# Block 0 of x loaded alone, block 1's squares summed on GpSimd, v panels queued behind conv's fetches, 30 unread products

## Chip, cores and metric

The kernel runs on the 8 cores of one Trainium2 chip. Each core works on its own rows and exchanges nothing with the others. The metric is the device time of the slowest core in microseconds. It is 1182.79 us before the change, the median of 3 runs.

## The reference, cut to what matters

One decoder layer is computed for 8 prompts of 2048 tokens and 128 samples of 8 tokens. Every core gets one prompt and 16 samples, which is T = 2176 token columns of width D = 1024. Only the first third of the layer bears on the change:

```python
mod = silu(c) @ w_ada + b_ada               # shift and scale per sequence
h = rmsnorm(x, g_norm1) * (1 + sc1) + sh1
proj = h @ w_in + b_in                      # [u, v | ga, gb | gate logits]
glu = ga * sigmoid(gb)
cv = causal_depthwise_conv(glu, width 31)   # per channel, along the tokens
v = layernorm(gelu(v)); a = (u * mix(v)) @ w_pa
...                                         # merge, w_o, SwiGLU FFN, final rmsnorm
```

## The kernel before

Activations lie transposed: 128 channels on the partitions, 8 channel chunks (c = 0 to 7), tokens along the free axis. The tokens are cut into five blocks of 512, 512, 384, 384 and 384 columns (b = 0 to 4); block 4 holds the last 256 prompt tokens and the 128 sample tokens. Everything is written out by hand for each engine; an engine runs its list in order and waits on counting semaphores.

**The opening.** `piece(b, i)` loads a part of x's block b into `XS[b]`; blocks 0 and 1 come as four pieces of 512 KB each (two chunks a piece), the others as two of 768 KB. The pieces go over two hardware queues, that of SP (q1 in the profile) and that of ScalarE (q10). GpSimd's own queue (q0) loads and casts to bf16 the weights: `ADAW`, eight panels of shift and scale weights, and the ring `W` of eight panel slots, into which `load(n)` brings panel n and for which `free(n)` waits until the panel eight before is used up. ScalarE squares a chunk (`square`, tile `sqx`). For blocks 0 and 1 TensorE adds the squares over chunks and partitions in fp32 with a matrix of ones (`norm1_squares`). For blocks 2 to 4 GpSimd adds the eight chunks (`add_norm1`, tile `acx`, seven additions), and TensorE sums over partitions with one product (`norm1_sum`). Then ScalarE takes the root (`root1`), VectorE the reciprocal (`recip1`, 3.4 us) and the product with x (`scale1`, count `v_xr`), and ScalarE (block 0, `a_h`) or VectorE (block 1, `v_h`) applies scale and shift (`modulate`). The shift and scale of chunk c come from 16 small products of TensorE on ADAW's panel c (`shift_scale` on TensorE, count `pe_ad`) and two operations of VectorE (`shift_scale` there, count `v_mod`).

**Products of h.** The GLU projection is done in 40 units, n = 0 to 39; a unit is one chunk of output channels (j) by one block: 8 products into the bank of gb and 8 into that of ga. Units 0 to 3 (blocks 0 and 1, j = 0 and 1) are woven into the opening: `first_products(c)` does chunk c of units 0 and 1, `second_products(c)` the gb half of units 2 and 3. `keep_warm` issues products whose result nobody reads. Units 4 to 15 are of 512 columns; from unit 16 on they are of 384. ScalarE takes the sigmoid of gb, VectorE multiplies (`glu(n)`, tiles `stg` and `gf`). The tables `N1_*` say beside which unit the steps of blocks 2 to 4 are done; `bias_rows` prepares two rows for a later product on VectorE.

**Conv.** When chunk j of the GLU is complete, ScalarE stores it (`stage(j)`, `stg` to the DRAM tensor `xg`), and SP fetches it back in another order (`fetch(j)`, tile `x`, rows of 288 bytes) behind the two stores of `gf` before it. Conv on TensorE goes in 16 rounds; round 0 stands behind unit 31 and needs `fetch(0)`, round 2 needs `fetch(1)` and so on. `spread` builds the bands of taps (tile `tw`) from `TAPS`. The `v` panels are 8 to 11 of the ring; they are first used after unit 39.

## Time and profile before

| | us |
|---|---|
| runs | 1182.04, 1182.79, 1386.0 |
| profiled execution, time | 1182.05 |
| its span (slowest core, 0) | 1181.0 |
| spans of the other cores | 1175.3 to 1180.7 |
| TensorE busy on core 0 | 1126.8, 95% of the span |
| TensorE waits for ScalarE's squares, in total | 19.4 |
| TensorE waits for conv's fetch | 10.3 |

The time of an execution is about 1 us more than its span. TensorE works nearly without a gap from 60 us to the end, so the rows of interest lie in the first 170 us. In a timeline row the first number is the start, the second the length from the first start to the last end of a merged row, and the bracket holds the idle time before it and what ended it.

### The profile page before, as it was taken

To read this page: it belongs to the slowest core of one execution; us is meant where nothing else is said; L and a number is where in the kernel's file an instruction comes from. 1 tells how busy PE (TensorE), PEld (TensorE's weight loads), DVE (VectorE), ACT (ScalarE), POOL (GpSimd) and SP (SyncE) were. 2 spreads that over 40 slices of the span, in tenths; PEclk is the share of its full clock that TensorE was granted. 3 is DMA by queue.
4 is the path that set the end of the run, shared out by engine and by line. 5 is a ranking of instruction groups with operands and counts; after the bars stand their busy time and mean duration, and the time that the engine had idled before them with its cause. 6 is when DMAs were issued, how large, how long until landed. Compare 5 with 4: busy or idle time off the path is not lost.

```text
span 1181.0 us, 19922 instructions; the slowest of 8 cores (1175.3 to 1181.0 us)
## 1 busy us (share of the span) xinstructions
PE 1126.8 (95%) x7033; PEld 625.9 (53%) x7102; DVE 574.2 (49%) x1086; ACT 409.3 (35%) x670; POOL 226.6 (19%) x294
## 2 busy tenths in 40 slices
PE   3899969999999999999999999999999999999996
PEld 1344547555555555555554545555555555555455
DVE  0736837587884554344446865122233222222498
ACT  2357526443332555712124763111000111111333
POOL 2043100233653000011106600000000000000443
PEclk9899989999999999999999999999999999999998
DMA  9998285601512112256565041711222221111034
GB/s 214 175 221 157 52 197 133 132 20 40 92 25 37 36 37 36 63 152 102 98 135 150 1 72 34 117 26 25 40 49 47 52 36 25 25 26 26 1 143 161
DMA packets 44296, 94.79 MB, mean 80 GB/s; under 512 B 21508, under 2 KB 24836, under 8 KB 43272
## 3 DMA queue, kind: packets, MB, share of 16 engines
q0 software_dynamic: 14400, 51.39, 26.4%
q1 hardware_dynamic: 25768, 35.04, 9.8%
q10 hardware_dynamic: 4032, 7.08, 1.8%
q8 instruction: 60, 0.98, 0.3%
q14 instruction: 36, 0.29, 0.1%
HBM read 129.28 MB, written 17.04 MB: 124 GB/s over the span
## 4 chain that ended last, share of the span: by engine, by line
PE 85%; DMA 6%; DVE 3%; issue 3%; ACT 2%; SPq 0%; DVEq 0%; ACTq 0%
PE ps L376 78%; PE ps L536 5%; DMA xs<-xt 5%; DMA x<-xg 2%; PE ps L373 1%; DVE xs L986 1%; DVE x1b L989 1%; DVE xm L986 0%; PE ps L531 0%; ACT hT L767 0%; ACT L767 0%; DVE stg L989 0%; ACT h L767 0%; SPq L1568 0%; ACT sqx L767 0%
## 5 line engine op out<-in xcount | busy, mean ns | idle before, releaser
L376 PE MATMUL ps<-hT,W 128*128 128x384 bf16 (+1 forms) x1591 | 320.1, 349 | 6.9 <-ACT sig L767 1.7
L376 PE MATMUL ps<-h,W 128*128 128x384 bf16 (+1 forms) x1739 | 323.6, 347 | 1.9 <-DVE act L986 0.8
L376 PEld LDWEIGHTS ps<-h,W 128*128 128x128 bf16 x1760 | 171.7, 98 | 152.1 <-issue 1.8
L376 PEld LDWEIGHTS ps<-hT,W 128*128 128x128 bf16 x1618 | 154.6, 98 | 137.4 <-issue 13.4
L1411 POOL DMA_DIRECT2D W<-wp x90 | 49.2, 552 | 688.5 <-PE ps L376 687.2
L986 DVE TENSOR_TENSOR act<-ps,sg 128x384 bf16<-128x384 f32 (+1 forms) x110 | 67.1, 611 | 234.1 <-PE ps L376 230.7
L767 ACT ACTIVATE sg<-ps 128x384 f32<-128x384 f32 (+1 forms) x110 | 58.6, 533 | 323.8 <-PE ps L376 323.5
L376 PE MATMUL ps<-act,W 128*128 128x384 bf16 (+3 forms) x956 | 162.2, 330 | 0.7
L376 PEld LDWEIGHTS ps<-act,W 128*128 128x128 bf16 x968 | 91.1, 98 | 72.8 <-issue 2.0
L989 DVE SCALAR_TENSOR_TENSOR x1b<-ps,modT,x1b 128x512 f32<-128x512 f32 (+3 forms) x128 | 77.4, 608 | 92.5 <-PE ps L376 92.2
L767 ACT ACTIVATE sgt<-ps,vecT 128x384 bf16<-128x384 f32 (+1 forms) x80 | 49.4, 623 | 151.0 <-PE ps L376 118.0
L536 PE MATMUL ps<-W,hT 128*128 128x512 bf16 x272 | 64.3, 379 | 1.3 <-issue 1.3
L376 PE MATMUL ps<-S,W 128*128 128x384 bf16 (+1 forms) x320 | 65.4, 347 | 0.0
L376 PE MATMUL ps<-nB,W 128*128 128x384 bf16 (+1 forms) x320 | 65.4, 347 | 0.0
L989 DVE SCALAR_TENSOR_TENSOR SA<-ps,vecT,sgt 128x384 bf16<-128x384 f32 (+1 forms) x40 | 26.8, 670 | 72.1 <-PE ps L376 40.2
L989 DVE SCALAR_TENSOR_TENSOR stg<-ps,vecT,sig 128x512 bf16<-128x512 f32 (+3 forms) x48 | 40.1, 857 | 42.8 <-ACT sig L767 22.9
L376 PE MATMUL ps<-SA,W 128*128 128x384 bf16 (+1 forms) x320 | 59.6, 347 | 0.0
L989 DVE SCALAR_TENSOR_TENSOR ps<-ps,vecT,sgt 128x384 f32<-128x384 f32 (+1 forms) x40 | 27.1, 678 | 65.7 <-PE ps L376 59.0
L767 ACT ACTIVATE tw<-taps,mask 128x384 bf16<-128x384 bf16 x80 | 42.2, 602 | 33.6 <-PE ps L376 33.6
L767 ACT ACT_TABLE_LOAD x36 | 46.2, 1283 | 17.0 <-DMA vecT<-vecs 8.0
L376 PE MATMUL ps<-tw,x 128*128 128x128 bf16 (+1 forms) x512 | 38.6, 217 | 10.3 <-DMA x<-xg 10.3
L376 PEld LDWEIGHTS ps<-SA,W 128*128 128x128 bf16 x320 | 31.3, 98 | 28.7 <-issue 1.6
(124 smaller groups left out, 1054.8 us busy)
## 6 DMA issues: line engine op xcount, KB each, us to landing
W<-wp POOLq DMA_DIRECT2D x74, 512.0 KB, 9.2
W<-wp POOLq DMA_DIRECT2D x16, 352.0 KB, 4.2
xs<-xt SPq DMA_DIRECT2D x6, 768.0 KB, 15.2
xg<-stg ACTq DMA_DIRECT2D x8, 576.0 KB, 10.8
x<-xg SPq DMA_DIRECT2D x8, 576.0 KB, 9.9
x1b<-xt SPq DMA_DIRECT2D x3, 1536.0 KB, 17.9
adaw<-wada POOLq DMA_DIRECT2D x8, 512.0 KB, 34.2
x1b<-xt SPq DMA_DIRECT2D x2, 2048.0 KB, 17.9
```

Source lines behind the costliest of these rows:

```text
L373: return e.transpose(out, in_, ident32)
L376: return e.matmul(out, lhsT=lhsT, rhs=rhs, start=k == 0, stop=k == last)
L536: ins = e.matmul(o_, lhsT=hT[:, k, tt * 128:(tt + 1) * 128], rhs=wide(n)[:, k % 4, :], start=False, stop=k == KC - 1)
L767: return e.activation(out=out, in_=in_, func=func, **kw)
L986: return e.tensor_tensor(out=out, in0=in0, in1=in1, op=op)
L989: return e.scalar_tensor_tensor(out=out, in0=in0, scalar=scalar, in1=in1, op0=op0, op1=op1)
L1411: e.dma_start(out=WR[n % NRING][:, 0:w], in_=wp[n][:, 0:w]).then_inc(d_w[n % NRING], 16)
```

## The change

It does five things.

1. x block 0's pieces are the only ones of x at first: three on ScalarE's queue, one on SP's. SP issues its two pieces of block 1 once block 0's last piece has landed, ScalarE its two after the squares of block 0. GpSimd loads `ADAW` panel 0 ahead of `W` 0 and 1.
2. Block 1's squares are added on GpSimd (seven additions of 512 columns) and summed by one product; `modulate(0, 0)` stands between the squares of block 1. The products of chunk c are issued behind the small products of chunk c + 1, with six unread products ahead of the small products of chunks 2 to 5 and three ahead of 6 and 7 (30), where there were 7, 7 and 4 (18) ahead of chunk 6, of chunk 7, and of the last products.
3. The square tiles of blocks 2 to 4 go round seven slots (`sq_slot`, `sq_before`) instead of four. Blocks 3 and 4 get their eight squares in one go beside unit 10 and unit 14. The sums and roots of blocks 3 and 4, the scaling, the sample rows and `spread` stand one to three units later.
4. `TAPS` is loaded behind block 2's additions and a wait for block 4's first piece, and `bias_rows` moves from unit 24 to unit 7.
5. GpSimd waits for `fetch(3)` (`d_x16[3]`) before it loads panels 8 and on.

```diff
-N1_SUM = {2: 8, 3: 11, 4: 15}
+N1_SUM = {2: 8, 3: 12, 4: 17}
...
-SPREAD_AT = {21: 0, 22: 1}
+SPREAD_AT = {23: 0, 25: 1}
...
+    def sq_slot(i):
+        return i % 4 if i < 16 else (i - 16) % 7
+    def sq_before(i):
+        if i < 16:
+            return i - 4
+        return i - 7 if i >= 23 else i - 4 if i < 20 else -1
...
         norm1_squares(0)
         e.wait_ge(a_cT, 1)
         shift_scale(0)
-        norm1_squares(1)
-        shift_scale(1)
-        shift_scale(2)
-        for c in range(3, KC):
+        for c in range(1, KC):
             if c == KC - 1:
-                second_products(5)
-            if c >= 6:
-                keep_warm(7)
+                for k in (3, 4, 5):
+                    second_products(k)
+            if 2 <= c < 6:
+                keep_warm(5, 6)
+            elif c >= 6:
+                e.wait_ge(v_xr, 16)
+                keep_warm(6, 3)
             shift_scale(c)
-            for k in {3: (0, 1, 2), 4: (3,), 5: (4,), 6: (5,), 7: (6,)}[c]:
-                first_products(k)
-            for k in {5: (0, 1, 2), 6: (3, 4), 7: (6,)}.get(c, ()):
-                second_products(k)
-        keep_warm(4)
+            first_products(c - 1)
+            if c == 1:
+                norm1_sum(1)
+            if c == 6:
+                for k in (0, 1, 2):
+                    second_products(k)
+        second_products(6)
         first_products(7)
         second_products(7)
...
@@ ScalarE @@
-        for b in range(2):
-            piece(b, 1)
-            piece(b, 3)
+        for i in range(3):
+            piece(0, i)
...
         for c in range(KC):
+            square(0, c)
+        piece(1, 1)
+        piece(1, 3)
+        root1(0)
+        for c in range(KC):
+            square(1, c)
+            if c == 3:
+                modulate(0, 0)
+        root1(1)
+        for c in range(1, KC):
             modulate(0, c)
...
@@ VectorE @@
-            if n == 24:
+            if n == 7:
                 bias_rows()
...
@@ GpSimd @@
-        load(0)
-        load(1)
         for c in range(KC):
             e.dma_start(out=ADAW[:, c, :], in_=wada[:, c, :]).then_inc(d_ada[c], 16)
+            if c == 0:
+                load(0)
+                load(1)
...
+        add_norm1(1)
         e.wait_ge(pe_ad, 8)
...
+        add_norm1(2)
+        e.wait_ge(d_xs[4][0], 16)
         e.dma_start(out=TAPS.rearrange("p g t -> p (g t)"), in_=wtap).then_inc(d_taps, 16)
-        add_norm1(2)
         add_norm1(3)
...
+        e.wait_ge(d_x16[3], 16)
         for n in range(8, 16):
             free(n)
             load(n)
...
@@ SP @@
-        for b in range(2):
-            piece(b, 0)
-            piece(b, 2)
+        piece(0, 3)
+        e.wait_ge(d_xs[0][3], 16)
+        piece(1, 0)
+        piece(1, 2)
```

In the opening on TensorE the order before, from the last product of squares of block 0 on, is this (`sqx` holds squares, `ones` the matrix of ones, `cT` the activated conditioning vectors):

```order
L376 MATMUL ps<-cT_49,adaw_85 128x17 [waits a_cT,d_ada0]
L376 MATMUL ps<-cT_49,adaw_85 128x17 x15
L376 MATMUL ps<-sqx_35_77,ones_2_44 128x512 [waits a_sq1]
L376 MATMUL ps<-sqx_36_78,ones_2_44 128x512 [waits a_sq1]
L376 MATMUL ps<-sqx_37_79,ones_2_44 128x512 [waits a_sq1]
L376 MATMUL ps<-sqx_38_80,ones_2_44 128x512 [waits a_sq1]
L376 MATMUL ps<-sqx_35_77,ones_2_44 128x512 [waits a_sq1]
L376 MATMUL ps<-sqx_36_78,ones_2_44 128x512 [waits a_sq1]
L376 MATMUL ps<-sqx_37_79,ones_2_44 128x512 [waits a_sq1]
L376 MATMUL ps<-sqx_38_80,ones_2_44 128x512 [waits a_sq1]
L376 MATMUL ps<-cT_49,adaw_85 128x17 [waits d_ada1,v_mod]
```

The same place after the change (`acx` is GpSimd's sum; the row of x6 is unread):

```order
L386 MATMUL ps<-cT_49,adaw_88 128x17 [waits a_cT,d_ada0]
L386 MATMUL ps<-cT_49,adaw_88 128x17 x15
L386 MATMUL ps<-cT_49,adaw_88 128x17 [waits d_ada1,v_mod]
L386 MATMUL ps<-cT_49,adaw_88 128x17 x15
L386 MATMUL ps<-hT_71,W_21_63 128x512 [waits a_h,d_w0]
L386 MATMUL ps<-hT_71,W_22_64 128x512 [waits d_w1]
L386 MATMUL ps<-hT_71,W_21_63 128x512
L386 MATMUL ps<-hT_71,W_22_64 128x512
L386 MATMUL ps<-acx_43_85,ones_2_44 128x512 [waits p_ac1]
L386 MATMUL ps<-hT_71,W_21_63 128x512 x6
L386 MATMUL ps<-cT_49,adaw_88 128x17 [waits d_ada2,v_mod]
```

The eight products of squares are gone, and the small products of chunk 2 now stand behind the sum of block 1 and six unread products.

On GpSimd, around the load of the taps, before:

```order
L1411 DMA W_27_69<-wp 128x2048
L1411 DMA W_28_70<-wp 128x2048
L1488 DMA taps_105<-wtap 128x6144
L1460 TENSOR_TENSOR acx_39_81<-sqx_35_77,sqx_36_78 128x384 [waits a_sq1]
L1460 TENSOR_TENSOR acx_39_81<-acx_39_81,sqx_37_79 128x384 [waits a_sq1,p_ac1]
```

and after, at the end of block 2's additions:

```order
L1481 TENSOR_TENSOR acx_42_84<-acx_42_84,sqx_41_83 128x384 [waits a_sq1,p_ac1]
L1481 TENSOR_TENSOR acx_42_84<-acx_42_84,sqx_35_77 128x384 [waits a_sq1,p_ac1]
L1513 DMA taps_108<-wtap 128x6144 [waits d_xs4_0]
L1481 TENSOR_TENSOR acx_43_85<-sqx_36_78,sqx_37_79 128x384 [waits a_sq1,pe_ss1]
L1481 TENSOR_TENSOR acx_43_85<-acx_43_85,sqx_38_80 128x384 [waits a_sq1,p_ac1]
```

The taps now stand behind a wait for x, and block 3's additions stand behind the taps.

On GpSimd, ahead of the v panels, before:

```order
L1497 MEMSET x_59_101 128x128x2 [waits v_h,a_h]
L1500 AFFINE_SELECT WT_50<-wsf_73_115 128x512 [waits d_wsf]
L1502 AFFINE_SELECT wsf_74_116<-wsf_74_116 128x512
L1505 AFFINE_SELECT WTS_51<-wsf_74_116 128x512 [waits p_ws]
L1411 DMA W_21_63<-wp 128x2048 [waits pe_gb]
```

and after:

```order
L1521 MEMSET x_62_104 128x128x2 [waits v_h,a_h]
L1524 AFFINE_SELECT WT_50<-wsf_76_118 128x512 [waits d_wsf]
L1526 AFFINE_SELECT wsf_77_119<-wsf_77_119 128x512
L1529 AFFINE_SELECT WTS_51<-wsf_77_119 128x512 [waits p_ws]
L1432 DMA W_21_63<-wp 128x2048 [waits d_x16_3,pe_gb]
```

Panel 8 and what stands behind it now wait for the fourth fetch.

## Rows read from the trace of the kernel before

**Rows 1.** The page: TensorE's busy time over the whole span.

```profile
PE 1126.8 (95%) x7033; PEld 625.9 (53%) x7102; DVE 574.2 (49%) x1086; ACT 409.3 (35%) x670; POOL 226.6 (19%) x294
```

**Rows 2.** The waits of TensorE, 0 to 500 us: total, times, longest.

```profile
PE ps L376 <- ACT sqx L767: 19.4, 3, 16.2
PE ps L376 <- DMA x<-xg: 10.3, 1, 10.3
...
PE ps L376 <- ACT sig L767: 1.7, 2, 1.3
...
PE ps L376 <- DVE gf L989: 1.1, 1, 1.1
```

**Rows 3.** Timeline of TensorE in the opening and the first full units.

```profile
49.92 4.92 PE L376 MATMUL ps<-hT,W 128*128 128x512 bf16 x13 [0.42 <-DVE hT L992]
...
59.38 24.12 PE L376 MATMUL ps<-hT,W 128*128 128x512 bf16 x109
```

**Rows 4.** Timeline of VectorE: block 1's reciprocal, first four scalings, and modulations.

```profile
40.25 3.35 DVE L1040 RECIPROCAL ps<-ps 128x512 f32<-128x512 f32 x1
...
43.77 2.47 DVE L986 TENSOR_TENSOR xs<-ps,xs 128x512 f32<-128x512 f32 x4
...
49.24 2.82 DVE L992 TENSOR_SCALAR hT<-xs,modT 128x512 bf16<-128x512 f32 x6
```

**Rows 5.** DMA queues: packets, MB, share; 0:10 (two), 10:16, 34:40, 56:60 us.

```profile
q10 hardware_dynamic: 306, 1.12, 44.7%
q1 hardware_dynamic: 335, 0.35, 16.2%
...
q10 hardware_dynamic: 129, 0.49, 23.8%
...
q0 software_dynamic: 278, 1.01, 102.6%
...
q1 hardware_dynamic: 201, 1.14, 85.1%
```

**Rows 6.** Timeline of ScalarE: the second half of block 0's squares, and block 4's.

```profile
22.18 2.19 ACT L767 ACTIVATE sqx<-xs 128x512 f32<-128x512 f32 x4 [4.52 <-DMA xs<-xt]
...
98.33 1.76 ACT L767 ACTIVATE sqx<-xs 128x384 f32<-128x384 f32 x4 [0.62 <-DMA xs<-xt]
```

**Rows 7.** Timeline of GpSimd: six of block 2's seven additions.

```profile
74.38 6.72 POOL L1460 TENSOR_TENSOR acx<-acx,sqx 128x384 f32<-128x384 f32 x6
```

**Rows 8.** DMA queue of SP, 76:80 us, beside GpSimd's.

```profile
q1 hardware_dynamic: 116, 0.61, 49.2%
```

**Rows 9.** Timeline of VectorE: one unit's product, and first and last operation of bias_rows.

```profile
76.77 1.15 DVE L989 SCALAR_TENSOR_TENSOR stg<-ps,vecT,sig 128x512 bf16<-128x512 f32 x1 [2.30 <-PE ps L376]
...
137.52 0.13 DVE L1011 TENSOR_SCALAR negm<-ident 2x1 f32<-2x1 f32 x1
...
140.52 1.27 DVE L989 SCALAR_TENSOR_TENSOR BR<-brt,negm,brf 2x1024 bf16<-2x1024 bf16 x1
```

**Rows 10.** Issues of DMAs ahead of conv: GpSimd's fourth v panel, SP's first two fetches.

```profile
145.28 0.53 POOL L1411 DMA_DIRECT2D W<-wp  x1 [2.04 <-PE ps L376]
...
143.75 0.64 SPq L1593 DMA_DIRECT2D x<-xg  x1
...
154.78 5.91 SPq L1593 DMA_DIRECT2D x<-xg  x1
```

**Rows 11.** DMA queues in 155:160 us (two rows) and 160:165 us.

```profile
q0 software_dynamic: 151, 0.54, 63.3%
...
q1 hardware_dynamic: 163, 0.05, 7.6%
...
q1 hardware_dynamic: 3503, 1.00, 94.7%
```

**Rows 12.** Timeline of TensorE: the first 24 products of conv rounds 0 and 1.

```profile
165.40 2.72 PE L376 MATMUL ps<-tw,x 128*128 128x128 bf16 x24 [10.27 <-DMA x<-xg]
...
172.29 1.50 PE L376 MATMUL ps<-tw,x 128*128 128x128 bf16 x24
```

More of the change, by code:

```diff
@@ L234, in build @@
     XS = [at(f"xs{b}", [128, KC, BLK[b][1]], F32, OFF_RD + (0, 16384, 32768, 0, 16384)[b]) for b in range(NST)]
-    SQ1 = [at(f"sqx{i}", [128, 512], F32, OFF_S + i * 2048) for i in range(4)]
+    SQ1 = [at(f"sqx{i}", [128, 512], F32, OFF_S + i * 2048 if i < 4 else OFF_RC + 28672 + (i - 4) * 2048) for i in range(7)]
     AC1 = [at(f"acx{i}", [128, 512], F32, OFF_S + 8192 + i * 2048) for i in range(2)]
@@ L401, in norm1_squares @@
                 e.wait_ge(a_sq1, KC * b + c + 1)
-                mm(bank(N1_BANK[b]), ones32, SQ1[c % 4], c, KC - 1).then_inc(pe_ss1, 1)
+                mm(bank(N1_BANK[b]), ones32, SQ1[sq_slot(KC * b + c)], c, KC - 1).then_inc(pe_ss1, 1)
         def norm1_sum(b):
             w = BLK[b][1]
-            e.wait_ge(p_ac1, 7 * (b - 1))
-            e.wait_ge(a_sig, 4)
-            e.wait_ge(v_glu, 4)
+            e.wait_ge(p_ac1, 7 * b)
+            if b >= 2:
+                e.wait_ge(a_sig, 4)
+                e.wait_ge(v_glu, 4)
             mm(bank(N1_BANK[b])[:, 0:w], ones32, AC1[b % 2][:, 0:w], 0, 0).then_inc(pe_ss1, 1)
@@ L429, in second_products, with keep_warm @@
                     ins.then_inc(pe_gb, 1)
-        def keep_warm(times):
-            e.wait_ge(v_xr, 16)
+        def keep_warm(bk, times):
             for i in range(times):
-                mm(bank(6), cols(N_GLU)[:, 0, 0:128], hT[:, 0, 0:512], 0, 0)
+                mm(bank(bk), cols(N_GLU)[:, 0, 0:128], hT[:, 0, 0:512], 0, 0)
         e.wait_ge(v_one, 1)
@@ L807, in act_program @@
         e.wait_ge(v_const, 2)
-        for b in range(2):
-            for c in range(KC):
-                square(b, c)
-            root1(b)
         for c in range(KC):
+            square(0, c)
[8 more added lines that the diff above has]
+        for c in range(1, KC):
             modulate(0, c)
@@ L853, in act_program @@
             act(SIG[n % 2][:, 0:w], bank(glu_banks(n)[0])[:, 0:w], AF.Sigmoid, bias=vcol(j, R_BIN + 3)).then_inc(a_sig, 1)
-            for b in range(2, NST):
-                if n in N1_SQUARE[b]:
-                    for c in range(4):
-                        square(b, 4 * N1_SQUARE[b].index(n) + c)
+            if n in N1_SQUARE:
+                b, c0, c1 = N1_SQUARE[n]
+                for c in range(c0, c1):
+                    square(b, c)
             if n - 1 in N1_SCALE:
@@ L1132, in dve_program @@
         shift_scale(5)
-        for c in range(6):
+        for c in range(4):
             modulate(1, c)
-        for c in (6, 7):
-            shift_scale(c)
+        shift_scale(6)
+        for c in range(4, 7):
             modulate(1, c)
+        shift_scale(7)
+        modulate(1, 7)
         for n in range(NG):
             glu(n)
-            if n == 24:
+            if n == 7:
                 bias_rows()
@@ L1568, in piece @@
             e.dma_start(out=XS[b][:, n * i:n * i + n, :].rearrange("p k t -> p (k t)"), in_=xt[:, l0:l0 + n * w]).then_inc(d_xs[b][i], 16)
-        for b in range(2):
-            piece(b, 0)
-            piece(b, 2)
+        piece(0, 3)
+        e.wait_ge(d_xs[0][3], 16)
+        piece(1, 0)
+        piece(1, 2)
         e.wait_ge(d_w[3], 16)
```

37 lines of the change are left out of this document (19 added, 18 removed).

## The prediction

> **What bounds the kernel now.** The busy line of the page comes first: TensorE works 1126.8 of 1181.0 us [rows 1], so only its gaps and what it does needlessly can be won. Its waits [rows 2] give the gaps that the change touches: 19.4 us for ScalarE's squares, all before 30 us, while x is still on its way; 10.3 us in one piece for conv's first fetch; 1.7 and 1.1 us in the units between. The rest of the list is below 3 us. Then the timeline: TensorE's opening ends with row 59.38, from which on it never stops for long [rows 3]. So there are three places with a price of their own: the opening up to the start of unit 4, units 4 to 31, and the start of conv. What is won at one of them is kept, since from 170 us on TensorE waits for nothing outside the chain of its own engines.
>
> Unit 4 starts at 66.3 us before: at 59.38 there are 32 products left of the opening (4 and 2 of chunk 6, 4 unread, 4 and 2 of chunk 7, 16 of ga for units 2 and 3), and 109 of them take 24.12 us, thus 0.216 us apiece at the upper level (2.4 GHz). A unit of 512 columns is 16 of them, 3.45 us; one of 384 takes 2.6.
>
> **Opening, the data.** GpSimd's queue alone moves 1.01 MB in 6 us, at all 16 engines' time (34:40), and a panel is 0.52 MB written, so a panel costs 3.1 us; SP's queue alone moves 1.14 MB in 4 us [rows 5]. Twelve panels and 4.2 MB of x are 37 + 15 us whatever the order: the whole still ends at about 55, and ADAW's last panel at 49. The change only says who comes first.
>
> Block 0: before, SP's queue carried the small constants (0.15 MB) and two pieces (1.05 MB), of which the second was squared at 22.18 [rows 6]. Now ScalarE's queue carries three pieces, 1.57 MB. It had moved 1.12 MB at 10 us and then 0.49 in 6 [rows 5], so it is through at 15.5, and with the 1.5 us by which the landing lagged in the same sum for SP's queue, at 17.0. Four squares (2.2), the last fp32 product (0.9), table load and root (2.0), reciprocal (3.4): block 0's factors are ready at 25.6 instead of 32.1.
>
> Block 1: its pieces now start at 16 to 17 (SP) and 20 (ScalarE, behind the squares), and share the engines with GpSimd's queue. At 0.08 MB/us for a queue among three and 0.11 among two the last piece lands at 33.5 (an estimate from these rows; 30 to 38 are possible). Then GpSimd: an addition of 384 columns takes 1.12 us [rows 7], one of 512 by its width 1.4 to 1.5. The last follows the last square at 34.7 and ends at 37, the product on TensorE at 38 to 39. Before, the eight products of squares ended at 38.0. So block 1 is not earlier at all; the lead of block 0 is spent.
>
> **Opening, the chain behind it.** VectorE's list asks for the shift of chunk 2 ahead of block 1's reciprocal, and the small products of chunk 2 stand on TensorE behind the sum and six unread products (1.3 us, or 2.6 if TensorE is at its lower level after waiting from 31 to 37). With 0.6 to 1.1 for the small products and 0.5 for VectorE the reciprocal starts at 42.6 instead of 40.25 [rows 4]. From there: 3.35, two groups of four scalings at 2.47, three pairs of small operations at 0.3, four modulations at 0.47, one pair, three modulations: 55.6. Before, the same point needed 49.24 + 2.82, 52.1 [rows 4]; so VectorE is 3.5 late. But TensorE was behind VectorE there: 13 products took 4.92 us, 0.38 apiece, which is the lower level of 1.2 GHz for most of them [rows 3], and 18 unread ones lay in its path, 14 of them behind the last scaling. Now three unread, small products of chunk 7 (57.2), VectorE and ScalarE for chunk 7 (58.6), 22 products (4.75): unit 4 at 63.4. That is **2.9 us earlier**. The bounds: 62.3 if TensorE is at the upper level throughout and block 1 comes as early as it did (4.0 won); 69 if block 1 lands 5 us later (3 lost). I take 2.9: the chain is made of rows, the landing lies in the middle. The 30 unread products cost nothing as such: 24 stand in steps of 2.7 us of VectorE's chain, of which TensorE's own work fills 1.5. Where VectorE is not the slower one, each is 0.22 or 0.43 us.
>
> **Units 4 to 31.** The 1.7 us for `sig` come where block 4's data landed at 98.2 (the squares of row 98.33 [rows 6] had waited for it) and where the root and its two table loads fell among short units and modulations. The data now has a lead and the root of block 4 is alone beside unit 18: both go. The 1.1 us for `gf` come from `bias_rows`, 137.52 to 141.8 on VectorE [rows 9], which goes from unit 24 to unit 7. There VectorE idles 2.3 us a unit [rows 9]; 2.0 of the 4.3 us hang over, and the bank that it has to give back is wanted 3.3 us later. Free. New is block 3: eight squares beside unit 10, the first addition 1.7 us after its gb half, seven additions in 7.9 [rows 7], 9.6; the product that waits for them stands behind unit 12, 8.6 after that half: **1.0 us of waiting**. Block 4 has 10.4 and waits for nothing. Sum: 2.8 - 1.0 = **1.8 us won**. The new wait of GpSimd for block 4's first piece stands ahead of block 3's additions, which could begin at 88.1. SP's queue must have moved 3.9 MB by then; about 0.85 by 58.5, then 0.15 MB/us beside GpSimd's queue [rows 8]: 79 to 80, and with a lag as at the last piece 82 to 86. The taps' 0.6 us of issue fit in as well. Free, but by 2 us only.
>
> **Conv.** Unit 31 ends at 150.4 (155.1 - 4.7). The first fetch is issued at 143.75 before, and lands at 164.9, though SP's queue moved 3503 packets in 160:165. In 155:160 it moved 163, GpSimd's 151 [rows 11]: as long as GpSimd's queue has panels (the fourth issued at 145.28 [rows 10]) the fetch's 288 bytes get a turn against 4 KB, one for one. The second fetch was issued only at 154.78 [rows 10], when its stored chunk was through the same crowd. With the panels behind fetch 3 only ScalarE's four stores are beside it, some 5 us of engine time. `bias_rows` is away too, so the second `gf` store ahead of the fetch goes 3 us sooner: fetch 0 is issued at about 138 and lands by 146, 4 us before it is needed. The wait of **10.3 us goes**, and with it the lower level behind it: 24 products took 2.72 instead of 1.50 [rows 12], 1.2 us, and the 24 small ones and 16 panel products behind them about 0.8 more by the same ratio: **2.0**. What is late next? Fetch 3 at about 152, then four panels in 12.4 us, 165 to 167, needed at 195. Between them lie the loads of panels 12 and 13, stores of samples, fetches 4 and 5, needed after 200. Bounds: 12.3 at best; 0 if something other than the panels holds the fetch.
>
> The Trainium skill ("DMA: Bandwidth & Descriptors", Queues, rings and completion order) says that an engine changes queues only after a whole packet of some 9 to 17 descriptors. By that a fetch of 2048 short rows, 128 an engine, would need 8 to 14 turns and would not have been starved by panels at all; the start of conv would then keep most of its wait, as in the second rival. The row shows one for one, so I go by the row.
>
> **Sum.** 2.9 + 1.8 + 12.3 = 17.0 us. 1182.05 (the profiled execution) - 17.0 = 1165.0, and the median is 0.7 above that execution: **1166 us**, 1.4% less. The other cores run the same program on as much data, so the slowest of them should move with core 0.
>
> **Rivals.** (1) The opening wins nothing or loses up to 3 us: block 1's last piece lands at 38 or later, since three queues share the engines just then, or TensorE stays at the lower level through the unread products. For it: the seven additions make a serial chain where TensorE had kept up; against it: nothing on VectorE's side is longer. 1169 to 1172. (2) The fetch is held by the stores and by SP's own order, not by the panels. For it: SP issued the second fetch 11 us after the first. Against it: 160:165 and the packet counts. 6 to 10 us of the wait stay: 1173 to 1178. (3) Slower: block 4's first piece lands late, and GpSimd stands before it with block 3's additions behind. TensorE then waits at unit 12, one us for each after 87.5, with 2 us more for the lower level. The last piece came at 98.2 before; at that time it costs 13 us, at 103 it eats up the gain, and 24 us more, to be over 2% slower, would need data at 126. Against it: less lies ahead of it now, the taps being behind. 1167 to 1190. (4) More than forecast: the opening's steps all at the upper level and block 1 in at 30 give 3 us more, 1161 to 1163; 2% would take 24 us, more than all gaps named here hold.
>
> **How the numbers follow.** Forecast 1162 to 1169: 0.62. Rival 1: 0.16. Rival 2: 0.09. Rival 3: 0.06, of which 0.02 beyond 2% slower. Rival 4: 0.07. The range of 8 in 10 takes in the forecast, rival 1 and most of rival 4: 1161 to 1173. A change of 2%, 23.7 us, is about what a measurement of this kernel can tell from none: faster by more 0.03, within 0.95, slower 0.02.
>
> **What the profile after would show.** The wait for `x<-xg` gone or under 1 us, and 24 products of round 0 in 1.5 us; few packets of GpSimd's queue between 135 and 150. VectorE's second reciprocal of 512 columns starting at 42 to 43, its first at 22. Unit 4 at 63 to 64. A wait of TensorE for `acx` of about 1 us behind unit 12, none for `gf`. I am wrong if block 1's squares end after 38, if GpSimd's issue of the taps comes after 88, or if a fetch still takes 15 us with GpSimd's queue empty.

## The result: 0.4% faster, where 1.4% was forecast

The changed kernel takes 1178.37 us (median of 6 runs, 1177.69 the fastest), the kernel before 1183.16 beside it: a ratio of 0.9963, with a 95% interval of 0.9949 to 0.9976. That is some 4.5 us won of the 17.0 forecast, and it lies outside the range of 1161 to 1173. One run of the six took 1379.04 us after and 1386.0 us before, with the cores of one die at a lower granted clock, and the ratio leaves these two out.

The page of the kernel after, to be set against [rows 1]: the span, and busy time by engine.

```profile
span 1177.5 us, 19930 instructions; the slowest of 8 cores (1171.9 to 1177.5 us)
...
PE 1121.4 (95%) x7030; PEld 624.3 (53%) x7100; DVE 573.6 (49%) x1086; ACT 408.4 (35%) x670; POOL 234.5 (20%) x301
```

The slowest core is now core 2. Next the waits of TensorE on it from 0 to 500 us, to be set against [rows 2] (total idle, waits, longest).

```profile
PE ps L386 <- ACT sqx L780: 10.4, 2, 9.3
PE ps L386 <- POOL acx L1481: 8.5, 1, 8.5
PE ps L386 <- DVE modT L1011: 8.2, 1, 8.2
PE ps L386 <- DVE cvt L1005: 6.2, 2, 4.8
PE ps L386 <- DVE stg L1008: 1.5, 1, 1.5
PE ps L386 <- DVE hT L1005: 1.4, 1, 1.4
```

The 10.3 us for `x<-xg` are gone from the list, and so are `sig` and `gf`. The first three rows lie in the opening. The name that the forecast did not have is `cvt`, 6.2 us in conv: TensorE waits there for VectorE's multiplication, and VectorE, as the rows further down show, for a store.

A single core shows its own luck, so the three stages are set side by side as means of all eight cores. Unit 4 starts 80 products ahead of block 2's sum product, at 0.216 us each; the other two points are read from TensorE's timeline.

| mean of 8 cores, us | before | after | moved | forecast |
|---|---|---|---|---|
| start of unit 4 | 64.8 | 66.3 | +1.5 | -2.9 |
| units 4 to 31, without the wait for the fetch | 89.2 | 88.4 | -0.8 | -1.8 |
| wait for the fetch | 9.2 | 0 | -9.2 | -10.3 |
| round 0 of conv to the first v product | 41.1 | 45.6 | +4.5 | -2.0 |
| from there to the end | 974.6 | 974.7 | +0.1 | 0 |
| span | 1178.9 | 1175.0 | -3.9 | -17.0 |

So two of the four terms have the wrong sign. Both have a chain that rows can show.

**Conv.** TensorE on core 2: the first 24 products of round 0, of which [rows 12] showed the ones before, and the two rounds with a wait.

```profile
155.48 1.50 PE L386 MATMUL ps<-tw,x 128*128 128x128 bf16 x24
...
181.28 1.50 PE L386 MATMUL ps<-tw,x 128*128 128x128 bf16 x24 [1.42 <-DVE cvt L1005]
...
191.11 2.72 PE L386 MATMUL ps<-tw,x 128*128 128x128 bf16 x24 [4.83 <-DVE cvt L1005]
```

Round 0 starts at once and at 2.4 GHz, as forecast. But at 191.11 the 24 products take 2.72 us again: the wait of 4.8 us and the lower level behind it have moved into a late round. VectorE at the same time, the row of a round that writes `cvs` for the samples, with the idle time ahead of it:

```profile
178.36 0.68 DVE L1005 TENSOR_TENSOR cvs<-ps,cbb 16x512 bf16<-16x512 f32 x1 [5.48 <-DMA csd<-cvs]
...
188.20 0.68 DVE L1005 TENSOR_TENSOR cvs<-ps,cbb 16x512 bf16<-16x512 f32 x1 [6.47 <-DMA csd<-cvs]
```

There are two tiles `cvs`, taken in turn, and VectorE may not write one until the store from it two rounds earlier, `csd<-cvs`, has landed. These are 16 KB each, in rows of 128 bytes. The issues of DMAs in 164:165 and 170:175 of the kernel after, its second and third such store (queue, count, KB, us to landing):

```profile
csd<-cvs ACTq DMA_DIRECT2D x1, 16.0 KB, 13.5
...
csd<-cvs ACTq DMA_DIRECT2D x1, 16.0 KB, 18.5
```

and its first and second in the kernel before, in 170:175 and 175:180:

```profile
csd<-cvs ACTq DMA_DIRECT2D x1, 16.0 KB, 2.0
...
csd<-cvs ACTq DMA_DIRECT2D x1, 16.0 KB, 9.7
```

18.5 us for 16 KB; the third store of the kernel before took 9.8. The reason stands in three more views of the kernel after. GpSimd's issues of v panels (two more follow, at 164.57 and 165.87):

```profile
161.39 2.15 POOL L1432 DMA_DIRECT2D W<-wp  x4 [23.62 <-DMA x<-xg]
```

what ScalarE's queue was given around the third store, a chunk of 576 KB in rows of 4.6 KB right ahead of it:

```profile
169.15 0.33 ACTq L861 DMA_DIRECT2D xg<-stg  x1
169.57 0.56 ACTq L849 DMA_DIRECT2D csd<-cvs  x1
```

and the three DMA queues in 180:185 (packets, MB, share of the time of the 16 engines):

```profile
q0 software_dynamic: 154, 0.57, 83.8%
q1 hardware_dynamic: 149, 0.04, 9.3%
q10 hardware_dynamic: 150, 0.14, 7.9%
```

Four panels come at once behind fetch 3 and two more as soon as their buffers are free, and from then on the three queues pass one packet each in turn: 154, 149, 150, as in [rows 11]. GpSimd's packets are 4 KB of a panel and take 84% of the time. What starved the fetch before now slows the stores of samples, and fetch 4 too (16.5 us from issue to landing, 13.5 before). A queue thus gets about 30 rows through in a microsecond, 4.3 us for the 128 rows of a store of samples. The rest of the 18.5 us is what stands ahead of it in its own queue: at 169.57 the rest of the chunk issued at 164.31, the store behind that one, and the chunk of 169.15, 128 rows each, all at the same pace. The chain of work that ended last has such a store of 18.5 us as a link of its own: `169.57 18.53 DMA csd<-cvs`.

**Opening.** ScalarE's squares of block 1, GpSimd's first four additions, TensorE behind them, and VectorE's two reciprocals, which answer to [rows 6, 7, 3, 4].

```profile
34.08 2.19 ACT L780 ACTIVATE sqx<-xs 128x512 f32<-128x512 f32 x4 [4.13 <-DMA xs<-xt]
...
34.91 5.48 POOL L1481 TENSOR_TENSOR acx<-acx,sqx 128x512 f32<-128x512 f32 x4 [2.47 <-ACT sqx L780]
...
40.54 2.05 PE L386 MATMUL ps<-acx,ones 128*128 128x512 f32 x2 [8.47 <-POOL acx L1481]
42.38 2.76 PE L386 MATMUL ps<-hT,W 128*128 128x512 bf16 x6
...
22.36 3.37 DVE L1059 RECIPROCAL ps<-ps 128x512 f32<-128x512 f32 x1 [15.09 <-ACT ps L780]
...
45.99 3.36 DVE L1059 RECIPROCAL ps<-ps 128x512 f32<-128x512 f32 x1
```

Block 0's factors come as forecast, its reciprocal at 22.4. Block 1's last four squares end at 36.3. Then nothing overlaps: four additions of 1.37 us to 40.4, a product at the lower level in 2.05, six unread products at that level in 2.76, the small ones of chunk 2, and the reciprocal at 46.0: 9.7 us behind the last square. Before, with the squares summed on TensorE as they came, it stood 4.8 behind (34.9 to 39.7, mean of the cores).

### The profile page after: what moved, and what is told of

It reads as the page before. It is cut to its first block, busy times and chain, and to the rows that moved or that the text cites. A ratio compares the mean times of both kernels' runs of the same rounds, so it can differ in the third digit from the quotient of the medians.

```text
span 1177.5 us, 19930 instructions; the slowest of 8 cores (1171.9 to 1177.5 us)
## 1 busy us (share of the span) xinstructions
PE 1121.4 (95%) x7030; PEld 624.3 (53%) x7100; DVE 573.6 (49%) x1086; ACT 408.4 (35%) x670; POOL 234.5 (20%) x301
## 4 chain that ended last, share of the span: by engine, by line
PE 88%; DMA 4%; DVE 3%; issue 2%; ACT 1%; POOL 0%; SPq 0%; DVEq 0%; ACTq 0%; POOLq 0%
PE ps L386 81%; PE ps L549 5%; DMA xs<-xt 3%; DMA csd<-cvs 2%; PE ps L383 1%; DVE xs L1005 1%; DVE x1b L1008 1%; DVE xm L1005 1%; PE ps L544 0%; DVE stg L1008 0%; POOL acx L1481 0%; ACT L780 0%; DVE ps L1059 0%; DVE ps L1343 0%; DVE bt L1008 0%
## 5 line engine op out<-in xcount | busy, mean ns | idle before, releaser
L386 PEld LDWEIGHTS ps<-S,W 128*128 128x128 bf16 x320 | 31.3, 98 | 27.5
```

Of the source, the lines that this page charges most:

```text
L386: return e.matmul(out, lhsT=lhsT, rhs=rhs, start=k == 0, stop=k == last)
```

## The experiments

Every ratio is to the kernel before on the same chip; the means are over the eight cores of the profiled execution.

**1. The gate taken out.** The changed kernel without the wait of the v panels.

```diff
-        e.wait_ge(d_x16[3], 16)
         for n in range(8, 16):
```

> The changed kernel without GpSimd's wait for the fourth fetch ahead of panel 8 (one line). Theory (the panels starve whatever small rows run beside them, and the wait only decides whether these are the fetch or the stores of the sample rows): the wait of TensorE for the first fetch is back at 5 to 9 us, less than before's 10.3 because bias_rows no longer delays the second gf store; the two waits for cvt (2.9 to 6.2 us) are gone, VectorE waits at most 2 us each for a sample store. Time 1178 to 1182. Rival (the fetch was held by the chunk stores and SP's order): the fetch wait stays at 0 without the gate too, time 1172 to 1175.

Measured: 1184.03 us, ratio 1.0005 (0.9995 to 1.0015). The wait is back in full, 9.2 to 11.2 us on every core; no core waits for `cvt`. TensorE's timeline on core 3, round 0:

```profile
167.06 2.72 PE L386 MATMUL ps<-tw,x 128*128 128x128 bf16 x24 [11.23 <-DMA x<-xg]
```

The three DMA queues in 155:160 of the same run:

```profile
q0 software_dynamic: 140, 0.51, 65.5%
q10 hardware_dynamic: 137, 0.56, 27.1%
q1 hardware_dynamic: 138, 0.04, 7.5%
```

One for one again, so it was the panels that held the fetch, and rival 2 (stores and SP's order) falls. That `bias_rows` is away, which should have brought the fetch forward, does nothing as long as the panels are there. The gate alone decides between a wait at round 0 and one later; the rest of the change is worth nothing without it.

**2. The panels spaced.** The changed kernel, with each panel's load behind a store of samples.

```diff
         for n in range(8, 16):
+            if n < 14:
+                e.wait_ge(d_csd[n % 2], 16 * ((n - 8) // 2 + 1))
             free(n)
```

> The changed kernel, where GpSimd also waits for the landing of sample store k ahead of panel 8 + k (k = 0 to 5), so that one panel at a time runs between two stores. Theory: neither the fetch nor the stores meet a queue of panels; both waits for cvt are gone, with the lower level behind them; 6 us less than the changed kernel on cores with 4 to 6 us of wait, so 1171 to 1174. Rival (the stores were slow for another reason, such as the fetches 4 and 5 or the chunk stores beside them): the waits for cvt stay above 3 us and the time within 1 us of 1178.

Measured: 1170.61 us, ratio 0.9891 (0.9877 to 0.9905), spans 1167.7 to 1169.7. The waits for `cvt` are gone on all cores, round 0 to v is 39.0 us instead of 45.6, a store lands in 6.8 (median, core 1). GpSimd's and VectorE's waits on core 1:

```profile
POOL W L1432 <- DMA csd<-cvs: 42.6, 5, 24.2
...
DVE cvs L1005 <- DMA csd<-cvs: 2.2, 1, 2.2
```

and the stores issued in 160:190:

```profile
csd<-cvs ACTq DMA_DIRECT2D x7, 16.0 KB, 6.8
```

GpSimd now stands 42.6 us, which costs nothing, VectorE once for 2.2, where it stood 11.8 in all on the same core of the kernel after. The chunk stores ahead of the samples are the same in this run, so it is the panels beside them that made the difference. Two lines give the 6.6 us back that the change lost here (45.6 - 39.0), and show by the way what the lower level behind the fetch's wait was worth: 41.1 before to 39.0, 2.1 us, forecast 2.0.

**3. The same gate on the kernel before**, nothing else of the change.

```diff
+        e.wait_ge(d_x16[3], 16)
         for n in range(8, 16):
+            if n < 14:
+                e.wait_ge(d_csd[n % 2], 16 * ((n - 8) // 2 + 1))
             free(n)
```

> The kernel before with the spaced panels of the run above and nothing else of the change. If the opening of the change costs 1 to 2 us, as a comparison of the same core says, and bias_rows and the tables bring about nothing: 1168 to 1172 (10.3 and 2 us of conv's start won), less than the changed kernel with spaced panels. If the change's opening brings 3 us as I forecast, it is the slower of the two.

Measured: 1174.27 us, ratio 0.9921 (0.9907 to 0.9934). The mean of the spans is 1168.3, against 1168.8 in run 2: on the mean core these three lines do everything that the whole change does, and the new opening and table bring nothing. They bring something on the slowest core: here core 7 ends at 1174.5, since x block 4 comes late to it.

```profile
110.58 6.18 PE L376 MATMUL ps<-hT,W 128*128 128x512 bf16 x16 [7.10 <-ACT sig L767]
```

ScalarE stands before the squares of block 4 with `sig` behind them, for 7.1 us on core 7 and 3.4 on core 2. With the changed table no core has that wait, in run 7 neither, where x's first blocks are loaded in the old order, nor in run 11, where the taps come early. So what takes it away is the table, with block 4's squares later, or the seven square tiles; no run tells these two apart. The forecast's term for it (1.7 us) came from core 0 alone; its worth is less on the mean and more on the slowest core.

**4. The table moved to take the two waits of 1.5 and 1.4 us out**, on run 2's kernel.

```diff
-N1_SQUARE = {5: (2, 0, 4), 6: (2, 4, 8), 10: (3, 0, 8), 14: (4, 0, 8)}
-N1_SUM = {2: 8, 3: 12, 4: 17}
-N1_ROOT = {2: 9, 3: 13, 4: 18}
+N1_SQUARE = {5: (2, 0, 4), 6: (2, 4, 8), 10: (3, 0, 8), 13: (4, 0, 8)}
+N1_SUM = {2: 8, 3: 13, 4: 17}
+N1_ROOT = {2: 9, 3: 14, 4: 18}
...
-N1_SAMPLE = 22
+N1_SAMPLE = 21
```

(`N1_SCALE` moves block 3 to units 15 and 16 and puts block 4 in two steps, at 19 and 20.)

> The changed kernel with spaced panels, and the table of blocks 3 and 4 altered: block 3's sum and root one unit later (13, 14), its scalings beside 15 and 16, block 4's squares beside 13, its scalings in two fours beside 19 and 20, the sample rows beside 21. Theory: TensorE's waits of 1.5 us behind unit 12 (seven additions in 9.6 us against 8.6) and of 1.4 us ahead of unit 24 (sample rows) are new costs of the change's table; both go, 2.5 to 3 us less than the run with spaced panels alone. Rival: ScalarE, with a root and eight squares in a row, becomes late instead and nothing is won.

Measured: 1171.71 us, ratio 0.9901 (0.9887 to 0.9915), no gain on run 2. The wait of 1.5 us is gone on every core, that of 1.4 on four (on cores 0, 2, 4 and 5 1.2 us of it stay), and one of 2.2 has come on every core, shown for core 7:

```profile
124.16 33.19 PE L386 MATMUL ps<-hT,W 128*128 128x384 bf16 x192 [2.19 <-ACT sig L780]
...
120.27 1.28 ACT L780 ACT_TABLE_LOAD   x1
```

It is not where the rival put it, at block 4's squares and block 3's root (102.4 to 109.0), but later: block 3's last four modulations, one unit later now, end at 120.3, block 4's root with its two table loads stands right behind them, and the next two `sig` come only at 123.44. A wait taken out of such a table by moving one row tends to turn up at the next crowded unit.

Then the opening, from run 2's kernel each time, so that conv is quiet.

**5. The six unread products ahead of chunk 2 out.**

```diff
-            if 2 <= c < 6:
+            if 3 <= c < 6:
                 keep_warm(5, 6)
```

> The changed kernel with spaced panels (the base of this group, 1170.6 us), without the six unread products ahead of chunk 2's small products. In the base they take 2.8 us at the lower level of 1.2 GHz, on the chain from the sum of block 1 to VectorE's second reciprocal. Theory (they lie on the path): the reciprocal starts 2.5 to 2.8 us sooner after the sum and unit 4 starts 1.5 to 2.8 us earlier; time 1168 to 1169. Rival (they pay for themselves by raising the clock): the lower level lasts longer by as much, unit 4 within 0.7 us of the base.

Measured: 1172.09 us, ratio 0.9878 (0.9859 to 0.9897). The second reciprocal comes 7.5 us after the last square instead of 9.7, so the six do lie in its way, by 2.2 us. But unit 4 starts 31.0 us after that square, in run 2 30.8: nothing of it arrives. TensorE's rows show where it goes. The first ten products behind the small ones of chunk 2 (four needed, six unread), on core 1 of run 2 and of this run:

```profile
45.91 2.32 PE L386 MATMUL ps<-hT,W 128*128 128x512 bf16 x10
...
46.12 4.42 PE L386 MATMUL ps<-hT,W 128*128 128x512 bf16 x10 [1.55 <-ACT hT L780]
```

Without the six TensorE is still at its lower level there (granted 0.50 in 42:48, where run 2 has 0.71) and the ten take 2.1 us longer, with the six that are left among them. So the first six did raise the clock sooner, and the price of leaving them out is paid by the next six. Block 1 itself landed 1.1 us later in this run, and the figures are taken from the last square for that reason.

**6. All 30 out.**

```diff
-                keep_warm(5, 6)
+                keep_warm(5, 0)
...
-                keep_warm(6, 3)
+                keep_warm(6, 0)
```

> The base without any of the 30 unread products. Theory (clock): with TensorE busy for about half of each 2.7 us step, the granted clock falls back to 1.2 GHz during the steps, as it did before between 49 and 55 us; the last products of units 0 to 3 run at it, and unit 4 starts 1 to 3 us later than in the run without only the first six. Rival: VectorE's chain sets the pace and hides the slower clock; same as that run or earlier by 0.6.

Measured: 1171.1 us, ratio 0.9865 (0.9845 to 0.9886), an interval that overlaps run 2's; the reading rests on the traces. Unit 4 starts 28.1 us after the last square, 2.7 less than in run 2. TensorE in 42:48 and 48:54 on core 1 (length; busy us and instructions of PE, PEld, DVE, ACT and POOL; then the granted clock), first of run 2:

```profile
42.00:48.00 6.00, 6.00 (x34) 2.48 (x33) 1.84 (x3) 2.20 (x3) 0.00 (x0) 0.71 1.05 169
48.00:54.00 6.00, 5.97 (x71) 3.41 (x69) 6.00 (x12) 1.63 (x2) 0.00 (x0) 1.00 1.04 173
```

and of this run:

```profile
42.00:48.00 6.00, 4.47 (x46) 2.22 (x45) 5.09 (x7) 2.90 (x4) 0.00 (x0) 0.51 1.02 171
48.00:54.00 6.00, 3.95 (x60) 2.17 (x58) 6.00 (x15) 1.63 (x2) 0.00 (x0) 1.00 1.06 162
```

On this core TensorE is busy throughout with the fillers and gets its upper level 1 to 2 us sooner; without them it is back at 1.00 by 48:54 as well, busy only 3.95 of 6 us. In 42:48 VectorE has worked 5.09 us instead of 1.84. It is not so on every core: four of the eight are granted 1.00 in 48:54, the others 0.73 to 0.93, where run 2 has 1.00 on all. Core 0 falls back once more:

```profile
54.00:60.00 6.00, 5.59 (x34) 2.49 (x34) 2.88 (x8) 1.07 (x2) 0.00 (x0) 0.72 0.40 72
```

and its unit 4 starts at 66.4, the latest of the eight. So the fillers do hold the clock; on the mean of the cores they cost the chain 2.7 us more than that is worth.

**7. x loaded as before, GpSimd still summing block 1.**

```diff
-        for i in range(3):
-            piece(0, i)
+        for b in range(2):
+            piece(b, 1)
+            piece(b, 3)
```

(and SP's side in the same way, without its wait for block 0's last piece)

> The base with x's pieces of blocks 0 and 1 issued as before the change (two of each on each queue, at once); GpSimd still sums block 1. In the changed kernel SP's and ScalarE's queues stand nearly empty for some 4 us between the blocks, and block 1's last piece lands at 33 to 36. Theory (loading block 0 alone is what makes block 1 late): the last piece lands at 30 to 32, GpSimd's sum ends 1.5 to 3 us sooner, unit 4 starts 1 to 3 us earlier although block 0's reciprocal starts 6 us later. Rival: block 0's lead is needed; unit 4 is later than in the base.

Measured: 1173.8 us, ratio 0.989 (0.9868 to 0.9911), which is that of run 2. The opening is later: the first reciprocal at 29.4 instead of 23.4, the last square of block 1 at 38.7 (36.5 to 37.0 in runs 5, 6 and 8 on the same chip, 35.9 in run 2), unit 4 at 69.3 instead of 66.7. ScalarE on core 1:

```profile
36.86 0.81 ACT L780 ACTIVATE hT<-xs,modT 128x512 bf16<-128x512 f32 x1 [4.40 <-DVE modT L1010]
```

ScalarE's list has block 0's first modulation between the two halves of block 1's squares. Once block 0's factors are late, that row stands for 4.4 us, and the last four squares follow it at 37.58 without a wait, so block 1's data was already there. The changed order of ScalarE rests on block 0's lead; what the lead is worth in the time of the kernel, this run doesn't show.

**8. Block 1 summed on TensorE as before**, block 0 still first (eight fp32 products instead of seven additions and one product; the counts of the other blocks' additions follow).

```diff
         shift_scale(0)
+        norm1_squares(1, 0, 4)
...
             if c == 1:
-                norm1_sum(1)
+                norm1_squares(1, 4, 8)
```

> The base with block 1's squares summed on TensorE again (eight fp32 products, four ahead of chunk 1's small products and four behind the first products), all else as in the base. Theory (the sum on GpSimd is the longer way: four additions of 1.37 us behind the last four squares, then a product at the lower level): the sum is ready some 3 us sooner, since the last product follows the last square by 1 to 2 us, and unit 4 starts 3 to 4 us earlier; time 1167 to 1168. Rival: TensorE's fp32 products at the lower level take 1.8 us each and are as late as GpSimd, within 1 us of the base.

Measured: 1171.37 us, ratio 0.9869 (0.9848 to 0.989). The second reciprocal is 4.9 us behind the last square instead of 9.7, unit 4 at 63.0, 26.1 behind that square where run 2 had 30.8: 4.7 us for the sum on GpSimd. (Two cores wait for block 2's sum among the 80 products from which the start of unit 4 is reckoned; that wait is taken off here and in run 9.) TensorE on core 0, block 1's first four products and its last four, each two rows in the trace:

```profile
27.75 5.69 PE L386 MATMUL ps<-sqx,ones 128*128 128x512 f32 x8 [6.61 <-ACT sqx L781]
...
34.55 3.60 PE L386 MATMUL ps<-sqx,ones 128*128 128x512 f32 x8
```

They are spread over the time in which the squares come, and only 2.6 us of them lie behind the last square, which ends at 35.6. Yet the median hardly moves, because of four cores (1, 3, 5, 6), which end 4 to 7 us after the other four. They are the four that wait for a sum of GpSimd, 2.7 to 4.0 us each: block 2's on cores 3 and 5, block 3's on 1 and 6. ScalarE (block 2's squares) and TensorE on core 5:

```profile
78.67 1.76 ACT L781 ACTIVATE sqx<-xs 128x384 f32<-128x384 f32 x4 [3.41 <-DMA xs<-xt]
...
84.43 0.88 PE L386 MATMUL ps<-acx,ones 128*128 128x384 f32 x2 [3.42 <-POOL acx L1482]
```

With unit 4 at 63 x block 2 is late: a shorter opening meets loads that are timed by something else. On cores 1 and 6 it is the new gate of GpSimd on block 4's first piece, ahead of block 3's additions. It lets the taps go only at 89.31 on core 1 and at 90.66 on core 6, where block 3's squares had begun at 87.34 and 87.60:

```profile
89.31 0.57 POOL L1513 DMA_DIRECT2D taps<-wtap  x1 [10.97 <-ACT sqx L781]
```

(the row names the squares; the list has only the wait for x before this load). The waits of 2.9 and 4.0 us for block 3's sum follow. That is rival 3's mechanism, in a kernel whose opening is shorter than that of the change.

**9. Both: the sum on TensorE and no unread products.**

```diff
-                keep_warm(5, 6)
+                keep_warm(5, 0)
...
-                keep_warm(6, 3)
+                keep_warm(6, 0)
```

> Spaced panels, block 1 summed on TensorE, and none of the 30 unread products. On the base the sum on TensorE brought unit 4 from 66.7 to 63.8 us on the mean of the cores, leaving the unread products out to 64.6. Theory (both shorten the same chain, which VectorE then sets): unit 4 at 61 to 62.5, but blocks 2 to 4 of x then come no sooner, and TensorE waits for GpSimd's sums (3 us on four cores of the run before) take back half; ratio to the kernel before 0.985 to 0.988. Rival: without them TensorE falls to 1.2 GHz in the steps, since it no longer waits idle before; unit 4 later than 63.8.

Measured: 1167.48 us, ratio 0.9871 (0.9855 to 0.9888). Unit 4 at 61.6, 26.0 us behind the last square where run 8 had 26.1: leaving out the unread products brings nothing on top of the sum on TensorE, and the ratio is run 8's too. The rival had the clock right, though unit 4 is not later than in run 8. Run 8 is granted 1.00 in 48:54 on every core, this run 0.50 to 0.66 on six of the eight, and run 10, with the same opening, 0.50 to 0.72 on seven; on its core 5:

```profile
48.00:54.00 6.00, 5.35 (x34) 2.06 (x32) 5.73 (x15) 1.99 (x3) 0.00 (x0) 0.50 1.04 167
```

TensorE waits between its steps and then runs the last products of the opening at the lower level. Waits of 2.5 and 2.1 us for block 2's sum come on cores 4 and 6; the slowest is core 7 (1166.1), whose unit 4 is the latest (64.0).

**10. And block 2's x earlier**, on run 9's kernel.

```diff
-        e.wait_ge(d_w[3], 16)
+        e.wait_ge(d_ada[7], 16)
         for b in range(2, NST):
...
-N1_SCALE = {10: (2, 0, 4), 11: (2, 4, 8), 14: (3, 0, 4), 15: (3, 4, 8), 19: (4, 0, 3), 20: (4, 3, 6), 21: (4, 6, 8)}
-N1_SAMPLE = 22
+N1_SCALE = {10: (2, 0, 4), 11: (2, 4, 8), 14: (3, 0, 4), 15: (3, 4, 8), 19: (4, 0, 4), 20: (4, 4, 8)}
+N1_SAMPLE = 21
```

> The run above, where SP issues block 2's pieces when ADAW's panel 7 has landed rather than W's panel 3 (some 6 us sooner), and the sample rows one unit earlier (block 4's scalings in two fours). Theory (x's landing is the next bound of units 7 to 12): the waits for GpSimd's sum of block 2 (2.7 to 4.0 us on some cores) go, the wait ahead of unit 24 falls from 1.4 to 0.5; ratio 0.982 to 0.986. Rival: W's panels 2 and 3 land after 62 then, and unit 4 waits for them.

Measured: **1165.18 us, ratio 0.9849 (0.9834 to 0.9864)**, the lowest of all, 2.3 us under run 9 on the same chip; the kernel as changed stood at 0.9963. By its page TensorE is busy 1126.5 us of a span of 1164.4, 97%. The waits of TensorE that are left between the opening and v:

```profile
PE ps L386 <- DVE stg L1009: 1.4, 1, 1.4
PE ps L386 <- DVE hT L1006: 0.6, 1, 0.6
```

Unit 4 starts at 61.8, v at 188.1. Of run 9's waits, the 1.4 us ahead of unit 24 is now 0.6 on every core, and the two for block 2's sum are gone: 0.8 us for the table and 0.6 for the load on the mean core, where the spans fall by 1.3. The load helps the two cores that had waited. The kernel keeps of the change the load order, the gate and the table, spaces the panels, and leaves out GpSimd's sum of block 1 and the unread products.

**11. The taps ahead of block 2's additions**, on run 2's kernel, without the wait for block 4's first piece.

```diff
-        add_norm1(2)
-        e.wait_ge(d_xs[4][0], 16)
         e.dma_start(out=TAPS.rearrange("p g t -> p (g t)"), in_=wtap).then_inc(d_taps, 16)
+        add_norm1(2)
```

> The base (changed kernel with spaced panels) with the taps loaded where they were before the change, ahead of block 2's additions and without the wait for block 4's first piece. Theory (the taps' 1.5 MB take turns from x): block 4 lands at 95 to 105 instead of about 90; on cores where it is after 100 TensorE waits 1 to 5 us; the slowest core 0 to 4 us longer. Rival: block 4's squares stand so much later now that nothing waits; same time as the base within 1 us.

Measured: 1170.57 us, ratio 0.9894 (0.9877 to 0.991), the same as run 2. The taps cost TensorE nothing where the later table takes block 4's squares at unit 14. Rival 3, that the gate on block 4 comes late, had no case in the kernel as changed either: there, GpSimd had its data at 85.33 on core 2 and at 86.56 at the latest on the others, against the 88 from which it would have cost:

```profile
85.33 0.57 POOL L1513 DMA_DIRECT2D taps<-wtap  x1 [3.20 <-DMA xs<-xt]
```

**12. `bias_rows` back at unit 24**, on run 2's kernel.

```diff
-            if n == 7:
+            if n == 24:
                 bias_rows()
```

> The base with bias_rows back beside unit 24. As forecast, its 4.3 us on VectorE cost TensorE 1 to 1.5 us there and nothing beside unit 7: 1 to 2 us more than the base. Rival (the sample rows' wait at unit 24 hides it): the same as the base.

Measured: 1171.98 us, ratio 0.9905 (0.9888 to 0.9921). Mean span 1169.4 against 1168.8 (run 11, on the same chip: 1168.3). The wait of TensorE for `gf` is there on every core, with 0.7 us, so the move is worth its 0.7 us and up to 1; as the intervals overlap, the times alone don't show it.

## Why the prediction was wrong

The mechanism at the start of conv was right, and what the forecast failed in stood behind it, in one sentence: "Between them lie the loads of panels 12 and 13, stores of samples, fetches 4 and 5, needed after 200". The rest of the steps, in order.

- **The fetch's wait goes**: right. 9.2 us on the mean core (10.3 was core 0's), and 2.1 for the lower level, forecast 2.0. The queues' counts went one for one in the kernel before, in run 1 (138 for the fetch, 140 and 137 beside it) and after (154, 149, 150), and in run 1 the whole wait was back. The other rule that the prediction weighed, whole packets of some 9 to 17 descriptors in turn (the Trainium skill, "DMA: Bandwidth & Descriptors", Queues, rings and completion order), was no case for a free fetch: if each queue hands over as many rows in its turn, the fetch is held as long as with one. Counts over 5 us fit both. Over half a microsecond, 156:156.5 in the kernel before, they don't:

```profile
q0 software_dynamic: 16, 0.06, 63.1%
q10 hardware_dynamic: 18, 0.08, 40.0%
q1 hardware_dynamic: 17, 0.00, 6.5%
```

  That is one row of each queue for each of 16 engines; turns of nine rows or more would come in bursts. In 157:157.5 it is 16, 18, 18, in 158:158.5 14, 14, 13. So the trace doesn't agree with the page in this case: the turn is one row.
- **What is late next**: this is the step that failed, for +6.6 us. The rule of one turn each had been read from [rows 11] and was applied to the fetch, not to what would stand beside the moved panels. It was as true for them: 16 KB in rows of 128 bytes are 128 packets, which need 128 turns, and so do the rows of the chunk store ahead of them in the same queue; the second and third of these stores took 9.7 and 9.8 us on core 0 before, and 13.5 and 18.5 on core 2 after. And the store was named as "needed after 200", when the one who needs it is not its reader but VectorE, which writes the same tile again two rounds later. Runs 1 and 2 show it from both sides: no gate, no such wait; panels in step with the stores, none either, and a ratio of 0.9891 where the change as it is has 0.9963.
- **Opening, the data**: block 0 as forecast (reciprocal at 22.4 on core 2, 23.3 on the mean, 22.2 forecast). Block 1's last square 35.8, forecast 34.7, inside its bounds.
- **Opening, the chain**: forecast 7.9 us from the last square to the second reciprocal, measured 9.4. Two terms are off. The additions behind the last square were taken as 2.3 us. ScalarE stood 4.1 us for chunk 4's data and then squared chunks 4 to 7 in one go, so GpSimd, at 1.37 us an addition, fell behind: of the four in a row 4.1 us lie behind the last square, from 36.3 to 40.4. And "The 30 unread products cost nothing as such": run 6 prices them at 2.7 us, what they give back in clock taken off. The product, at the lower level, took 2.05, forecast 1 to 2. What follows from the second reciprocal to unit 4 was 20.8 us forecast and 21.1 measured. So unit 4 came 2.9 us after its forecast of 63.4.
- **The base**: the other 1.5 us of the opening's miss of 4.4 are the base. 66.3 us was the profiled core's start of unit 4 before; the mean core's was 64.8. A gain must be reckoned from the mean when what is slow is the luck of one core's loads. The sentence "the slowest of them should move with core 0" was wrong: the slowest core was 0 before and 2 after, and gained 3.5 us of span.
- **Units 4 to 31**: 0.8 us won, 1.8 forecast. `gf` gone as forecast (run 12 brings back 0.7), `sig` gone (run 3 shows what it was on two other cores). The wait at unit 12 is there, for `acx` 1.47 us, forecast 1.0. (The row names `stg`; of that the product needs only what was done long before, while GpSimd's last addition ended at 100.1.) Missed was a wait of 1.4 us ahead of unit 24 for the modulated rows of the samples (`hT` in the list above), as `N1_SAMPLE` goes from 21 to 22 behind three steps of block 4. The wait at unit 12:

```profile
100.48 0.88 PE L386 MATMUL ps<-acx,ones 128*128 128x384 f32 x2 [1.47 <-DVE stg L1008]
```

- **The rivals**: rival 1 came true (the opening loses 1.5, forecast "nothing or up to 3", for the reason that it gave, the serial chain of additions), rival 2 fell by run 1, rival 3 by the row 85.33 and run 11 (its mechanism shows on two cores of run 8, where the opening is shorter). The case that decided had no place among them: that the gate starves what comes behind it. With rival 1 alone the time would have been within the range; the stores took it out at the upper end.
- **The sign** held, by about 4.5 us, and "within 2%" too. That run 10 wins 17.2 us against the kernel before on its chip says that as much was there to be won; that it is the 17.0 of the forecast is chance, as its terms are others.

**Open** is whether the sum on TensorE with the unread products kept (run 8's opening) and run 10's table and load of block 2 would do better than run 10: runs 8 and 9 are equal from the last square to unit 4, one with the clock held and one without the products in the way, and no run keeps only as many as the clock needs. Why cores 3 and 5 have block 2's piece late in run 8, and cores 1 and 6 block 4's, is not explained. Runs 1 to 4, 5 to 8 and 9 to 12 were on three chips, and the kernel before has mean spans of 1178.9, 1181.1 and 1178.4 us on them, so differences of a microsecond across these groups are no evidence by themselves.

## What to carry to other kernels

A gate that moves bulk loads out of a transfer's way puts them in another's: list every small-row DMA that is in flight in the new window, its stores too, and ask for each who waits to write its buffer again. Space bulk loads by the progress of the consumer (one per store) rather than letting all go at one signal. Count also what stands ahead of a small store in its own queue. Summing on the idle engine is no gain where its last inputs come together and the busy engine would have done most of the sum beside their arrival. Unread products that hold the clock are weighed on every core, and again when the chain around them gets shorter; and a term read from the slowest core is checked on the others before it enters a sum.

## What the runs showed of the hardware

- Three queues with packets of 4 KB, 288 bytes and 4.6 KB or 128 bytes pass one packet each in turn, in three kernels and in two places of the program: 151/163, 140/138/137, 154/149/150 in 5 us, and 16/17/18 in half a microsecond. A store of 16 KB took 2.0 us at best and 18.5 beside a queue of panels and behind a chunk store in its own, more than twice the median of a 576 KB fetch in the same kernel (8.6 us, from the page).
- With the gaps in TensorE's work filled it was granted 1.00 in 48:54 on all cores of runs 2 and 8. Unfilled it was 1.00 on four cores of run 6 (core 1 busy 3.95 of 6 us) and 0.73 to 0.93 on the others, and 0.50 to 0.66 on six cores of run 9. After 8.5 us of waiting, one fp32 product of 512 columns (two rows of the trace) took 2.05 us, and six bf16 ones 2.76, 0.46 apiece; the ten behind took 0.23.
- GpSimd's fp32 addition of 512 columns takes 1.37 us each, in a series where each waits for the last; 384 columns had taken 1.12 [rows 7], so the time isn't in proportion to the width (1.37 to 1.12, where 1.49 would be).
